# Layer-norm moments from accumulated sums on VectorE and ScalarE, in a two-layer hybrid mixer with experts

**Profile.** The page is one execution under the profiler, slowest core; times in us unless marked ns, Lnnn a source line. Parts: engine busy times, 40 slices in busy tenths (PEclk is TensorE's granted clock), DMA queues, the critical chain, the costliest instruction groups (busy, mean ns, idle before and its releaser), DMA issues.

```text
span 2713.1 us, 32510 instructions
## 1 busy us (share of the span) xinstructions
PE 2467.9 (91%) x12669; PEld 1517.5 (56%) x12669; DVE 923.3 (34%) x1794; ACT 624.7 (23%) x1170; POOL 346.9 (13%) x401
## 2 busy tenths in 40 slices
PE   5999899999999888989995999899999898989884
PEld 3768556788885533434332768567886433434331
DVE  3345566622224720001004534556331820001003
ACT  2331345622220111111012422446331010111100
POOL 1241000001111220000002530000011220000001
PEclk7999999999999999999998999999999989999997
DMA  9571001322217599999996560004333789999994
GB/s 287 192 259 47 7 1 13 84 64 61 70 43 229 223 370 425 427 424 419 427 424 224 185 219 32 7 5 97 96 93 144 285 356 425 427 422 407 426 419 148
DMA packets 219896, 604.35 MB, mean 223 GB/s; under 512 B 65280, under 2 KB 141456, under 8 KB 186592
## 3 DMA queue, kind: packets, MB, share of 16 engines
q1 hardware_dynamic: 192354, 528.64, 51.5%
q0 software_dynamic: 24512, 63.13, 6.6%
q10 hardware_dynamic: 2880, 10.49, 1.0%
HBM read 585.70 MB, written 38.16 MB: 230 GB/s over the span
## 4 chain that ended last, share of the span: by engine, by line
PE 68%; DMA 15%; DVE 10%; ACT 3%; issue 2%; SPq 1%; POOL 1%; DVEq 0%; ACTq 0%; POOLq 0%
PE slot L1164 22%; PE abank L726 18%; PE vbank L726 10%; DMA arena<-in_w_down_e 6%; DMA arena<-in_w_up_e 5%; PE slot L1061 3%; PE vbank L937 2%; DVE nmx L1586 1%; DMA arena<-in_w_in 1%; DVE stat L1299 1%; PE vbank L884 1%; PE slot L964 1%; PE vbank L718 1%; ACT arena L2120 1%; PE abank L820 1%
## 5 line engine op out<-in xcount | busy, mean ns | idle before, releaser
L1164 PE MATMUL slot<-arena 128*64 128x512 f32 (+2 forms) x3264 | 829.2, 618 | 81.1 <-DMA arena<-in_w_up_e 48.6
L1164 PEld LDWEIGHTS slot<-arena 128*64 128x64 f32 (+2 forms) x3264 | 299.3, 147 | 557.6 <-issue 545.6
L726 PE MATMUL abank<-round,round 128*128 128x512 f32 (+1 forms) x1792 | 492.6, 355 | 7.4 <-DVE round L1396 4.2
L726 PEld LDWEIGHTS abank<-round,round 128*128 128x128 f32 x1792 | 318.4, 189 | 70.9 <-issue 13.3
L1937 DVE TENSOR_TENSOR arena<-slot,arena 128x512 f32<-128x512 f32 x76 | 52.6, 692 | 789.9 <-ACT arena L2254 506.5
L726 PE MATMUL abank<-hT_low,round 128*128 128x512 f32 (+1 forms) x896 | 317.9, 355 | 0.0
L726 PE MATMUL vbank<-round,round 128*128 128x512 f32 (+3 forms) x1248 | 291.9, 363 | 4.2 <-issue 3.1
L726 PEld LDWEIGHTS vbank<-round,round 128*128 128x128 f32 x1248 | 216.8, 190 | 38.7 <-issue 5.6
L726 PEld LDWEIGHTS abank<-hT_low,round 128*128 128x128 f32 x896 | 168.8, 188 | 23.9 <-issue 0.5
L1678 DVE TENSOR_TENSOR arena<-vbank,arena 128x512 f32<-128x512 f32 x72 | 43.4, 603 | 304.4 <-PE vbank L726 304.1
L1061 PE MATMUL slot<-arena 128*128 128x512 f32 x320 | 141.8, 605 | 3.4 <-POOL arena L2408 3.4
(11 more groups left out here) (302 smaller groups left out, 2712.5 us busy)
## 6 DMA issues: line engine op xcount, KB each, us to landing
arena<-in_w_up_e SPq DMA_DIRECT2D x44, 2048.0 KB, 19.2
arena<-in_w_down_e SPq DMA_DIRECT2D x44, 2048.0 KB, 23.7
arena<-in_w_gate_e SPq DMA_DIRECT2D x40, 2048.0 KB, 27.0
arena<-in_w_gate_e SPq DMA_DIRECT2D x48, 1024.0 KB, 19.2
arena<-in_w_ada POOLq DMA_DIRECT2D x80, 512.0 KB, 5.0
arena<-in_w_up_e SPq DMA_DIRECT2D x40, 1024.0 KB, 10.8
arena<-in_w_down_e SPq DMA_DIRECT2D x40, 1024.0 KB, 30.3
arena<-in_w_in SPq DMA_DIRECT2D x48, 512.0 KB, 4.2
```

Of the source, the lines that this page charges most:

```text
L726: last = pe.matmul(to, x, y, start=(k == 0 and q == 0), stop=(k == len(terms) - 1 and q == 2))
L1164: last = pe.matmul(to[at, cols], x[:, at], w[:, at_w, :], start=first, stop=final)
```

**Timings so far.**

- median of three runs: 2711.09 us (2709.33 to 2712.0)
- profiled execution, its own time: 2714.97 us
- its span: 2713.1 us
- granted TensorE clock, mean: 0.965
- TensorE matmul busy: 2467.9 us (91%)
- VectorE busy: 923.3 us (34%)
- ScalarE busy: 624.7 us (23%)
- GpSimd busy: 346.9 us (13%)
- chain that ended last: PE 68%, DMA 15%, DVE 10%, ACT 3%

**Computes.**

```python
x = layer_norm(alpha * x + g_a * y_lat, ln1_g[l], ln1_b[l])     # after the token mixers' projection
h_f = modulate(x, sh_f, sc_f)                                   # a second normalisation, of the new x
# ... the hierarchical mixture of experts on h_f gives f_lat ...
x = layer_norm(alpha * x + g_f * f_lat, ln2_g[l], ln2_b[l])     # the merge
# then modulate(x, sh_a, sc_a) of the next layer normalises x once more
```

**Patch.** VectorE's residual step now also writes the row sum (the accumulated output of the same instruction), in place of the two statistics instructions and the aggregation. ScalarE turns the sum into minus the mean, and squares the centred row with an accumulated sum; GpSimd scales that sum by 1/1024 as it adds the epsilon. This holds for both norms of the projection stage, save those of a layer's last tile, and for the first norm of the merge between the layers. The second norm after that merge, and the last merge, stay as they were. ScalarE's work is reordered for it: in the merge between the layers the first two spreads stand ahead of the split of the value weights, and in the projection stage the last tile's row store now stands ahead of that tile's router copies.

```diff
+                if L + 1 < DEPTH:
+                    dve.scalar_tensor_tensor(T, x_sb[:, t, :], ALPHA, T, ALU.mult, ALU.add, mv2[:, t, 0:1]
+                                             ).then_inc(stats_ready, 1)
+                else:
+                    link(dve.scalar_tensor_tensor(T, x_sb[:, t, :], ALPHA, T, ALU.mult, ALU.add))
+                    moments(T, t, mv).then_inc(stats_ready, 1)
...
-                    link(dve.scalar_tensor_tensor(T, x_sb[:, t, :], ALPHA, T, ALU.mult, ALU.add))
-                    moments(T, t, mv).then_inc(stats_ready, 1)
+                    if n < nq - 1:
+                        dve.scalar_tensor_tensor(T, x_sb[:, t, :], ALPHA, T, ALU.mult, ALU.add, mv[:, t, 0:1]
+                                                 ).then_inc(stats_ready, 1)
+                    else:
+                        link(dve.scalar_tensor_tensor(T, x_sb[:, t, :], ALPHA, T, ALU.mult, ALU.add))
+                        moments(T, t, mv).then_inc(stats_ready, 1)
...
+                    if n < nq - 1:
+                        dve.scalar_tensor_tensor(x_sb[:, t, :], T, rstd[:, t:t + 1], rows["ln_b"], ALU.mult, ALU.add,
+                                                 mv2[:, t, 0:1]).then_inc(stats_ready, 1)
...
-                value_upper()
+                def merge_spread(t):
+
+                    act.wait_ge(stats_ready, merge_norm(L - 1, t))
+                    act.activation(mv2[:, t, 0:1], mv2[:, t, 0:1], ACT.Copy, scale=-1.0 / D).then_inc(means_ready, 1)
+                    act.wait_ge(means_ready, sums_to(L - 1, "s12", t + 1))
+                    act.activation(merge_junk, t12[t % 2], ACT.Square, bias=mv2[:, t, 0:1], scale=1.0,
+                                   accum_out=mv2[:, t, 1:2]).then_inc(spread_ready, 1)
+
                 if L == 0:
+                    value_upper()
                     act.wait_ge(mod_formed, 1)
                 else:
+                    merge_spread(0)
+                    merge_spread(1)
+                    value_upper()
                     act.wait_ge(vec_taken, mark["modT", L])
                     centred(0)
...
+                    if L and t + 2 < NTILES:
+                        merge_spread(t + 2)
                     if L and t + 1 < NTILES:
                         centred(t + 1)
...
+                def spread(src, t, into, site, count):
+
+                    act.wait_ge(stats_ready, RB(L, "s8") + site)
+                    act.activation(into[:, t, 0:1], into[:, t, 0:1], ACT.Copy, scale=-1.0 / D).then_inc(means_ready, 1)
+                    act.wait_ge(means_ready, count)
+                    act.activation(junk, src, ACT.Square, bias=into[:, t, 0:1], scale=1.0, accum_out=into[:, t, 1:2]
+                                   ).then_inc(spread_ready, 1)
+
...
-                for n in range(last - 1):
-                    if n >= 2:
-                        router_rows(n - 2)
-                    store_rows(n)
-                for n in range(last - 3, last - 1):
-                    router_rows(n)
-                store_rows(last - 1)
-                for n in range(last - 1, last + 1):
-                    router_rows(n)
-                store_rows(last)
+                for n in range(last + 1):
+                    if n >= 3:
+                        router_rows(n - 3)
+                    if n < last:
+                        spread(tt8[n % 2], qt[n], mv, out_norm(n), sums_to(L, "s8", 2 * n + 1))
+                    if n:
+                        store_rows(n - 1)
+                    if n < last:
+                        spread(x_sb[:, qt[n], :], qt[n], mv2, out_norm2(n), sums_to(L, "s8", 2 * n + 2))
+                for n in range(last - 2, last):
+                    router_rows(n)
+                store_rows(last)
+                router_rows(last)
...
-                link(pool.tensor_scalar(tmp, var, EPS, None, ALU.add))
+                link(pool.tensor_scalar(tmp, var, share, EPS, ALU.mult, ALU.add))
```

More of the change, by code:

```diff
@@ L360, in whole @@
             return t[:, :].rearrange("p (k a b) -> p k a b", k=shape[0], a=shape[1])
+        junk, merge_junk = whole("junk", 167, 0, (1, D))[:, 0, :], whole("merge_junk", 88, 0, (1, D))[:, 0, :]
         place = [whole(f"place{kb}", kb, 0, (NTILES, P)) for kb in (152, 162)]
@@ L437, in program @@
         slots_zero = sem("slots_zero")
+        means_ready, spread_ready = sem("means_ready"), sem("spread_ready")
         bars = {e: sem(f"phase_{e}") for e in ("pe", "dve", "act", "pool", "sp")}
@@ L520, in RB, with sums_to, projected, merged @@
             return base + {"h1": 0, "cq": NTILES, "s8": 2 * NTILES, "s12": 2 * NTILES + 2 * len(qtiles(L))}[stage]
+        def sums_to(L, stage, n):
+            def projected(k):
+                return 2 * (len(qtiles(k)) - 1)
+            def merged(k):
+                return NTILES if k + 1 < DEPTH else 0
+            base = sum(projected(k) + merged(k) for k in range(L))
+            return base + (n if stage == "s8" else projected(L) + n)
         def out_norm(n):
@@ L1321, in merge_last @@
                 T = t12[n % 2]
-                dve.wait_ge(stats_ready, merge_norm(L, n))
-                link(dve.scalar_tensor_tensor(T, T, mv[:, t, 0:1], rows2["ln_g"], ALU.subtract, ALU.mult))
+                if L + 1 < DEPTH:
+                    dve.wait_ge(spread_ready, sums_to(L, "s12", n + 1))
+                else:
+                    dve.wait_ge(stats_ready, merge_norm(L, n))
+                if L + 1 < DEPTH:
+                    link(dve.scalar_tensor_tensor(T, T, mv2[:, t, 0:1], rows2["ln_g"], ALU.add, ALU.mult))
+                else:
+                    link(dve.scalar_tensor_tensor(T, T, mv[:, t, 0:1], rows2["ln_g"], ALU.subtract, ALU.mult))
                 dve.wait_ge(rstd_ready, merge_norm(L, n))
@@ L1682, in _, with centred_by @@
                 nq = len(qt)
+                def centred_by(n):
+                    return ALU.add if n < nq - 1 else ALU.subtract
                 def logits(n):
@@ L1712, in affine @@
                         dve.wait_ge(rows8_in, 16 * NROWS8 * (L + 1))
-                    dve.wait_ge(stats_ready, RB(L, "s8") + out_norm(n))
-                    link(dve.scalar_tensor_tensor(T, T, mv[:, t, 0:1], rows["ln_g"], ALU.subtract, ALU.mult))
-                    dve.wait_ge(rstd_ready, RB(L, "s8") + out_norm(n))
-                    link(dve.scalar_tensor_tensor(x_sb[:, t, :], T, rstd[:, t:t + 1], rows["ln_b"], ALU.mult, ALU.add))
-                    moments(x_sb[:, t, :], t, mv2).then_inc(stats_ready, 1)
+                    if n < nq - 1:
+                        dve.wait_ge(spread_ready, sums_to(L, "s8", out_norm(n)))
+                    else:
+                        dve.wait_ge(stats_ready, RB(L, "s8") + out_norm(n))
+                    link(dve.scalar_tensor_tensor(T, T, mv[:, t, 0:1], rows["ln_g"], centred_by(n), ALU.mult))
+                    dve.wait_ge(rstd_ready, RB(L, "s8") + out_norm(n))
+                    if n < nq - 1:
+                        dve.scalar_tensor_tensor(x_sb[:, t, :], T, rstd[:, t:t + 1], rows["ln_b"], ALU.mult, ALU.add,
+                                                 mv2[:, t, 0:1]).then_inc(stats_ready, 1)
+                    else:
+                        link(dve.scalar_tensor_tensor(x_sb[:, t, :], T, rstd[:, t:t + 1], rows["ln_b"], ALU.mult, ALU.add))
+                        moments(x_sb[:, t, :], t, mv2).then_inc(stats_ready, 1)
                 def modulated(n):
@@ L1723, in modulated @@
                     T = tt8[n % 2]
-                    dve.wait_ge(stats_ready, RB(L, "s8") + out_norm2(n))
+                    if n < nq - 1:
+                        dve.wait_ge(spread_ready, sums_to(L, "s8", out_norm2(n)))
+                    else:
+                        dve.wait_ge(stats_ready, RB(L, "s8") + out_norm2(n))
                     link(dve.scalar_tensor_tensor(T, x_sb[:, t, :], mv2[:, t, 0:1], rows[f"sc{c}"],
-                                                  ALU.subtract, ALU.mult))
+                                                  centred_by(n), ALU.mult))
                     dve.wait_ge(rstd_ready, RB(L, "s8") + out_norm2(n))
@@ L2289, in link, with deviation @@
                 pool.wait_ge(pchain, st["p"])
-            def deviation(var, dst):
-                pool.wait_ge(stats_ready, st["r"] + 1)
+            def deviation(var, dst, spreads=0):
+                share = 1.0 / D if spreads else 1.0
+                if spreads:
+                    pool.wait_ge(spread_ready, spreads)
+                else:
+                    pool.wait_ge(stats_ready, st["r"] + 1)
                 tmp = ptmp[:, st["r"] % NTILES:st["r"] % NTILES + 1]
-                link(pool.tensor_scalar(tmp, var, EPS, None, ALU.add))
+                link(pool.tensor_scalar(tmp, var, share, EPS, ALU.mult, ALU.add))
                 pool.tensor_tensor(dst, tmp, nh[:, 0:1], ALU.pow).then_inc(rstd_ready, 1)
@@ L2349, in _ @@
                 else:
-                    deviation(mv[:, 0, 1:2], rstd[:, 0:1])
```

(12 more changed lines are left out.)

**Outcome.** Run time stayed within half a per cent, up by 0.35%.

The changed kernel takes 2718.86 us (median of 20 runs, 2711.71 to 2725.48), the kernel before 2709.49 us (20 runs, 2701.6 to 2715.76). The ratio is 1.0035, with a 95% interval of 1.0026 to 1.0043: some 9.5 us slower. The profiled execution of after took 2720.88 us itself, with a span of 2719.0 us, a mean granted clock of 0.962, VectorE busy for 890.4 us (923.3 before) and ScalarE for 656.0 us (624.7 before). So the work moved as planned, and the time went the other way.

What follows compares the result with a forecast made beforehand. TensorE was taken as the limit in most of the span, with gains only where VectorE sets the pace. Terms 4 + 0.3 + 1.3 + 1.5 = 7 us gave 2704 us, range 2699 to 2710.

Steps and rivals of the forecast that it cites:

- 4 us from the merge between the layers: Merge: moments of tiles 0, 1 and 2, 3 x 1.51 us, leave VectorE ahead of the next layer's first product; 4 us.
- 1.6 us from VectorE's shorter chain in the two projection stages: Projection stages: one of VectorE's two moments goes; 0.3 us in the first layer, 1.3 us in the second.
- 1.5 us from an earlier store: Projection stages: the rows' last store goes ahead of the last router copies, up to 1.6 us earlier; 1.5 us both layers.
- runs under VectorE's next tile: Merge: ScalarE's negation and square, with sum read and signals, have 1.6 us of latency, hidden under VectorE's next tile.
- give nothing: Merge: TensorE is busy again from about 1490 us on, so later tiles bring no gain.
- the other tile that the forecast looked at: Merge: tile 1; the next layer's first product waits until tiles 0 and 1 are both normalised.
- The way to the other side: ScalarE table reload or late value weights cost a few us per layer, making 2717 us; slower by over 0.2%: 0.09.
- a reload of a function table: ScalarE: the square forces a function table reload; one of two ways to a few us per layer, 2717 us.
- a late upper half of the value weights: Merge: the upper half, behind two spreads, comes late for the 4.44 us split; a few us per layer, 2717 us.
- 3.1 us had been summed with the store: Projection stages: 0.3 us first layer, 1.3 us second layer, and 1.5 us for the earlier store in both.

**Why the prediction was wrong.**

The forecast was 7 us faster, 2704 us, with 4 us from the merge between the layers, 1.6 us from VectorE's shorter chain in the two projection stages and 1.5 us from an earlier store. The kernel became 9.5 us slower.

- **The main cause.** In the merge, ScalarE's square of tile t+2 was put behind its copies of tile t out of PSUM. GpSimd's step for that square stands ahead of its step for the second norm of tile t+1, and TensorE and ScalarE can only go on with tile t+1 after that norm. This closed a circle of ScalarE, GpSimd and TensorE of 11.6 to 12.1 us a tile, where VectorE had set a pace of 8.5 to 9.5 us. The last centred tile came 74.31 us after the first summing product instead of 64.30. With the merge changed alone the kernel took 2718.95 us (2710.2 before) and the merge 74.27 us: the whole loss. With the whole change kept and only the four squares moved ahead of the copies, it took 2702.65 us and the merge 60.59 us.
- **The step that failed.** The prediction said that the square's 1.6 us of latency "runs under VectorE's next tile", and that later tiles "give nothing" since TensorE is busy there from about 1490 us on. It costed the square by itself and looked at its place in ScalarE's order only for the first two tiles. The latency was right: from the tiny copy at 1462.95 to GpSimd's start at 1464.53 it is 1.58 us. But from tile 2 on the square waits behind 4 us of copies (2.92 and 1.05 us), which themselves wait for TensorE, and the busy digit of a slice of 68 us said nothing of the waits that TensorE then had ahead of tiles 1, 3 and 4 (4.75, 4.74 and 3.55 us).
- **What of the merge was right.** The first centred tile did come 2.34 us earlier, and VectorE had the second moments of tile 1, the other tile that the forecast looked at, 26.1 us after the first summing product instead of 30.0. That is the 4 us of the forecast; but GpSimd turned to them only 4.1 us later (1481.22 to 1485.27), behind the square of tile 2. With the squares ahead of the copies the merge is 3.7 us shorter than before (60.59 against 64.30). How much of this reaches the end is not settled: that kernel has a ratio of 0.9969 (0.9959 to 0.9979), the one with the projection stages changed alone and the merge as before 0.9981 (0.9967 to 0.9994).
- **The way to the other side.** The prediction named a reload of a function table and a late upper half of the value weights. Neither occurred: both traces have nine table loads of 1.28 us, none of them at a square (the first square ran 1.15 us), and the split of the value weights started at 1470.29, right behind VectorE's step, with its 4.44 us. The way that was taken, a wait in another engine's order, was not named.
- **ScalarE's load is not the cause.** Six such squares added to the kernel before at these places, with nobody waiting for them, left it at 2709.37 us (ratio 0.9994, 0.9982 to 1.0006).
- **The projection stages.** Alone they made the kernel 5 us faster (2703.6 us, interval 1.6 to 8.9), where 3.1 us had been summed with the store. In the second layer the last store of the modulated rows leaves 13.82 us after the last tile's first step (2150.31 to 2164.13) where it took 16.35 us (2143.46 to 2159.81), and from the stage's first output product to the end the profiles of the four kernels with the changed projection show 623.9 to 626.0 us, those of the three without it 627.2 to 629.2: some 3 us. In the first layer the size is not settled. The first expert product ends at 965.90, 966.58, 971.94 and 973.89 us in the four profiles with the change and at 967.40, 972.04 and 972.35 in the three without it; these are two groups some 5 us apart, which go with TensorE's granted clock from 920 to 973 us (0.84 to 0.87 in the earlier group, 0.72 to 0.81 in the later one) and not with the change. Within the earlier group the change is ahead by 0.8 to 1.5 us, within the later one by nothing. What that stage gives or takes does pass on: the merge began 482.9 to 483.3 us after the end of that product in all seven profiles.
- **GpSimd's share of the circle.** In each of the last three turns GpSimd's first step for the square takes 1.28 us and the power of the second norm 1.41 or 1.42. The first step took 0.19 us at 1464.53, beside a step of VectorE that reads PSUM and one input from SBUF, and the power 0.57 us at 1525.66, with VectorE idle. VectorE's two normalising steps, which the same square releases, run at just the times of the long ones (1495.08 and 1497.15, 1.29 and 1.28 us). That is some 1.9 us of the 11.6. The Trainium skill, in "SBUF — State Buffer", section "Who interferes with whom", says that a VectorE instruction with two SBUF inputs contends with a GpSimd instruction that reads SBUF. The trace agrees: beside the split of the value weights, two instructions with two SBUF inputs and 4.44 us together, GpSimd's two steps took 2.16 and 2.44 us. That this part of the circle could be had back by itself was argued from the rows and not tried.

**What to carry to other kernels.**

When work moves to an engine with room, its price is not its duration but its place in that engine's order: write down what stands ahead of it there and what those instructions wait for, for a middle tile and not only the first. If the consumer serves several producers in a fixed order, follow one tile around all engines and sum the circle; here six squares of 1.5 us were free where nobody waited, and four of them cost 10 us behind copies that waited for another engine. Moving these four ahead of the copies gave 16 us, without one instruction fewer.

**What was not expected of the hardware.**

- Waits of TensorE cost twice. In the stretch 1500 to 1540 us the granted clock was 0.83 after the change, against 0.93 and 0.98 in its two halves before. After waits of 4.75, 4.74 and 3.55 us the eight turns of a tile took 1.76 to 1.97 us, where they took 1.03 to 1.09 with no such wait (granted clock 0.50 from 1512.2 to 1516.2 us, the lower level), and the first products of the value projection behind them 0.63 instead of 0.40 us. The kernel before shows it too, with turns of 1.97 us after a wait of 8.35 and 1.32 after one of 3.39.
- The sum that VectorE writes beside its result costs a separate read of 0.08 us, against 1.51 us for the statistics; ScalarE's read of its sum takes 0.19 us behind a square of 1.15 us.
- The start of the merge lay between 1449.2 and 1457.0 us in the seven profiles, whichever part was changed. It followed the end of the first expert product at 482.9 to 483.3 us, and that end moved with TensorE's clock in the stretch before it. A difference of a few us in the end of single profiles tells nothing here. The merge's own time is steady: 64.30, 64.41 and 64.59 us in the three kernels that have it as it was.
